# Output sums of a gated recurrence: another place on TensorE and ScalarE

### Which function is being tuned?

```python
def hgrn2_mixer(proj, lb, o_norm_g):
    q, f_raw, inp, gate = jnp.split(proj, 4, axis=-1)
    ...
    f = lb_h + (1.0 - lb_h) * jax.nn.sigmoid(fr)
    log_f = jnp.log(jnp.maximum(f, MIN_FORGET))
    k = 1.0 - f
    o = hgrn2_chunked(heads(q), k, heads(inp), log_f)   # S_t = diag(f_t) S_{t-1} + k_t v_t^T, o_t = S_t^T q_t
    o = o.transpose(0, 2, 1, 3)
    o = rms_norm(o, o_norm_g.reshape(HGRN_HEADS, HGRN_HEAD_DIM))  # per-head norm
    return o.reshape(B, T, HGRN_WIDTH).astype(proj.dtype) * jax.nn.silu(gate)
```

### Which lines change?

On TensorE the output sums of unit i-3 come after the gate projection of unit i, and the sum of squares of unit i-3 comes between the second and the third of the four blocks of the value projection. On ScalarE the square of unit i-3 comes after the exponential of unit i.

```diff
--- before.py
+++ after.py
@@ -1028,8 +1028,6 @@
                 proj(pe, BF_, wf, 0, g)
             else:
                 opm_pe(pe, l, next(fill), BF_)
-            if i >= 3:
-                hg_o_pe(pe, l, i - 3)
             if i < NU:
                 pe.wait_ge(*hold(BG_, "hsgt", (l, i)))
                 proj(pe, BG_, wf, 128, g).then_inc(*up("pe_hFG", (l, i)))
@@ -1038,10 +1036,7 @@
             else:
                 opm_pe(pe, l, next(fill), BG_)
             if i >= 3:
-                k = i - 3
-                pe.wait_ge(*hold(BQ_, "hLnS", (l, k)))
-                pe.wait_ge(*at("hSQ", (l, k)))
-                acc(pe, ps[:, BQ_, :], [(onesb, hg_H(k)["sq"])]).then_inc(*up("pe_hSS", (l, k)))
+                hg_o_pe(pe, l, i - 3)
             if 0 <= i - 2 < NU:
                 k = i - 2
                 H = hg_H(k)
@@ -1064,9 +1059,13 @@
                 pe.wait_ge(*landed(W["qv", l][h]))
                 pe.wait_ge(*hold(BV_, "hvtk", (l, k)))
                 for c in range(4):
+                    if c == 2 and i >= 3:
+                        hg_ss_pe(pe, l, i - 3)
                     ins = acc(pe, ps[:, BV_, c * 128:(c + 1) * 128],
                               [(hT[:, kc, g * GS + c * 128:g * GS + (c + 1) * 128], wq[:, kc, 128:256]) for kc in range(8)])
                 ins.then_inc(*up("pe_hV", (l, k)))
+            elif i >= 3:
+                hg_ss_pe(pe, l, i - 3)
             if 0 <= i - 2 < NU:
                 k = i - 2
                 H = hg_H(k)
@@ -1096,6 +1095,11 @@
                 else:
                     kv_values_pe(pe, 0, i - 10, BG_)
 
+    def hg_ss_pe(pe, l, k):
+        pe.wait_ge(*hold(BQ_, "hLnS", (l, k)))
+        pe.wait_ge(*at("hSQ", (l, k)))
+        acc(pe, ps[:, BQ_, :], [(onesb, hg_H(k)["sq"])]).then_inc(*up("pe_hSS", (l, k)))
+
     def hg_o_pe(pe, l, k):
         H = hg_H(k)
         pe.wait_ge(*hold(BO_, "hr1", (l, k)))
@@ -1109,10 +1113,6 @@
 
     def hg_act(act, l):
         for i in range(NU + 3):
-            if i >= 3:
-                k = i - 3
-                act.wait_ge(*at("pe_hO", (l, k)))
-                act.e.activation(hg_H(k)["sq"], ps[:, BO_, :], AF.Square).then_inc(*up("hSQ", (l, k)))
             if i < NU:
                 fg = hg_FG(i)
                 act.wait_ge(*at("pe_hFG", (l, i)))
@@ -1120,6 +1120,10 @@
                     act.wait_ge(*at("hkk", (l, i - 3)))
                     act.wait_ge(*at("hsgt", (l, i - 3)))
                 act.e.activation(fg, ps[:, BF_:BF_ + 2, :], AF.Exp, scale=-1.0).then_inc(*up("hE1", (l, i)))
+            if i >= 3:
+                k = i - 3
+                act.wait_ge(*at("pe_hO", (l, k)))
+                act.e.activation(hg_H(k)["sq"], ps[:, BO_, :], AF.Square).then_inc(*up("hSQ", (l, k)))
             if 0 <= i - 2 < NU:
                 k = i - 2
                 act.wait_ge(*at("pe_hT", (l, k)))
```

### What does the profiler show before the change?

One profiled execution on the slowest core, in us unless ns is written; L12 is line 12 of the kernel. 1 busy time (PEld: TensorE's weight loads), 2 busy tenths in 40 slices (PEclk: granted clock), 3 DMA queues, 4 the chain that ended last, 5 costly groups with the idle time before them and its releaser, 6 DMA issues.

```text
span 3662.6 us, 54485 instructions; the slowest of 8 cores (3650.4 to 3662.6 us)
## 1 busy us (share of the span) xinstructions
PE 3363.4 (92%) x18920; PEld 1628.6 (44%) x18920; DVE 1492.7 (41%) x2411; ACT 1801.8 (49%) x2783; POOL 780.5 (21%) x947
## 2 busy tenths in 40 slices
PE   3779889999989988999999858999998998899999
PEld 1445434444444433444445423444445554344444
DVE  2546534221456535211155457211246774431222
ACT  3657556224547555244436743443247885554322
POOL 2558501000022101000010032010017883100000
PEclk8989999999999999999999979999999999999999
DMA  6132222442320013343235402343312222133233
GB/s 138 18 41 30 30 31 33 52 56 37 47 30 13 13 18 41 47 58 40 36 45 119 111 12 29 53 58 41 39 24 32 30 30 30 24 41 40 36 41 104
DMA packets 259880, 160.03 MB, mean 44 GB/s; under 512 B 4768, under 2 KB 248736, under 8 KB 259616
## 3 DMA queue, kind: packets, MB, share of 16 engines
q0 software_dynamic: 225888, 116.24, 25.7%
q1 hardware_dynamic: 33728, 40.31, 3.5%
HBM read 255.98 MB, written 16.78 MB: 74 GB/s over the span
## 4 chain that ended last, share of the span: by engine, by line
PE 76%; DVE 8%; ACT 7%; issue 5%; DMA 2%; POOL 1%; DVEq 0%; ACTq 0%; POOLq 0%; SPq 0%
PE ps L429 73%; DVE hT L496 2%; DVE scr L1228 2%; ACT scr L1132 1%; ACT scr L1134 1%; ACT mixT L1122 1%; DVE xT L760 1%; PE ps L1403 1%; POOL scr L1312 1%; ACT scr L1126 1%; DVE mixT L692 1%; ACT scr L670 1%; ACT scr L673 1%; DMA wslot<-wup 1%; PE ps L1404 0%
## 5 line engine op out<-in xcount | busy, mean ns | idle before, releaser
L429 PE MATMUL ps<-hT,wslot 128*128 128x512 bf16 x6944 | 1568.1, 382 | 81.5 <-DVE mixT L692 37.3
L429 PE MATMUL ps<-mixT,wslot 128*128 128x512 bf16 (+1 forms) x4640 | 1071.7, 381 | 40.6 <-DVE xT L760 11.3
L429 PEld LDWEIGHTS ps<-hT,wslot 128*128 128x128 bf16 x6944 | 671.4, 98 | 884.6 <-issue 133.8
L820 DVE TENSOR_TENSOR xT<-ps,xT 128x512 f32<-128x512 f32 x512 | 351.7, 691 | 1191.7 <-PE ps L429 1191.7
L801 ACT ACTIVATE scr<-ps 128x512 f32<-128x512 f32 x512 | 304.8, 595 | 867.4 <-PE ps L429 865.9
L429 PEld LDWEIGHTS ps<-mixT,wslot 128*128 128x128 bf16 x4640 | 454.0, 98 | 597.0 <-issue 68.0
L429 PE MATMUL ps<-scr,wslot 128*128 128x512 bf16 (+1 forms) x1120 | 274.3, 370 | 0.0
L803 ACT ACTIVATE mixT<-scr 128x512 bf16<-128x512 f32 x384 | 241.7, 629 | 36.2 <-ACT scr L801 1.1
L416 POOL DMA_DIRECT2D wslot<-wdn x64 | 56.0, 874 | 734.9 <-PE ps L429 734.9
L416 POOL DMA_DIRECT2D wslot<-wup x64 | 56.2, 879 | 622.5 <-PE ps L429 622.5
L429 PE MATMUL ps<-scr,cstb 128*128 128x512 bf16 x462 | 144.5, 384 | 34.4 <-ACT scr L1503 9.5
(11 more groups left out here) (159 smaller groups left out, 3373.6 us busy)
## 6 DMA issues: line engine op xcount, KB each, us to landing
wslot<-wup POOLq DMA_DIRECT2D x64, 512.0 KB, 6.1
wslot<-wdn POOLq DMA_DIRECT2D x64, 512.0 KB, 6.1
wslot<-win POOLq DMA_DIRECT2D x53, 512.0 KB, 6.5
wslot<-wout POOLq DMA_DIRECT2D x24, 512.0 KB, 6.1
xT<-x SPq DMA_DIRECT2D x8, 1024.0 KB, 24.4
wslot<-wkv POOLq DMA_DIRECT2D x16, 512.0 KB, 6.4
y<-xT SPq DMA_DIRECT2D x6, 1024.0 KB, 4.2
ud<-scr SPq DMA_DIRECT2D x8, 512.0 KB, 6.8
```

What stands on the lines that cost most here:

```text
L429: ins = pe.e.matmul(out, a, b, start=i == 0, stop=i == len(pairs) - 1)
L820: dve.e.tensor_tensor(xT[:, o, gs(g)], ps[:, mlp_bank["dn", l, hp, o, g], :], xT[:, o, gs(g)], ALU.add).then_inc(*up("dnadd", (l, hp, o, g)))
```

### How long did it take before?

| | |
|---|---|
| time, median of 3 runs | 3663.76 us |
| profiled execution, its own time | 3664.24 us |
| its span (slowest core; 3650.4 to 3662.6 us over the cores) | 3662.6 us |
| busy: TensorE, ScalarE, VectorE, GpSimd | 92%, 49%, 41%, 21% of the span |
| stretch 2800 to 2900 us (last layer's recurrence): TensorE, ScalarE, VectorE, GpSimd busy | 91.99, 82.09, 69.98, 82.06 us |
| the same stretch, granted TensorE clock | 1.00 |
| stretch 300 to 400 us (first layer's recurrence): TensorE, ScalarE, VectorE, GpSimd busy | 95.38, 78.64, 67.30, 83.10 us |
| stretch 60 to 440 us, TensorE's waits for L1312 | 7.6 us in 18 waits |

### What did the forecast say?

The prediction took the loop of engines, one turn per 512-token unit (about 9.2 us), as the bound. Turn growth of 22 us plus some 3 us for weight loads gave 3688 us, between 3668 and 3700.

### Did it help?

Change in run time: +0.9%.

The changed kernel takes 3697.5 us (median) against 3663.9 us: 1.009 times as long, 95% interval 1.0076 to 1.0104, 33.6 us slower. In some executions one half of the chip ran at a lower granted clock; the ratios leave those out, for the experiments the profiled execution's own time stands beside the ratio in place of a median, and where the profiled execution is one of them (experiment 3) its figures are those of the other half, cores 0 to 3.

A forecast was written before the change was run, and what follows sets the result against it.

The forecast's parts named there:

- Step 1: TensorE's gate projection, put ahead of the state-copy wait, waits for the gate's product on VectorE: only 0.40 us won.
- Step 2: ScalarE's logarithm starts about 4.3 us after the gate projection starts, instead of 3.49: 0.8 us lost.
- Step 3: One turn of the recurrence loop grows by about 0.4 us, to 9.6.
- Step 4: Both layers: 22 us over some 56 units, plus some 3 us where GpSimd issues a weight load before scaling keys.
- The other side: If the gate projection needn't wait for the gate product, state-copy waits (16.5 and 7.6 us) go: about 3640 us.

The follow-up runs named there:

- experiment 3: The kernel of before with the sum of squares alone moved into the value projection: 1.0047 times before, interval 1.0022 to 1.0072.

### Why was the prediction right, and where its sum was off?

**Main cause.** The change did not take TensorE's wait away but moved it, and made the loop behind it longer. The gate projection overwrites the bank that the gate's product on VectorE reads. Put ahead of the output sums, it waits for that product (29.3 us in 30 turns of the last layer; before, the output sums waited 16.5 us in 22 turns for the copy of the state). That wait closes the loop: of a turn of the last layer, 0.39 us were won at it and 0.73 us lost on the way to it, behind the later logarithm, and the turn grew from 9.21 to 9.57 us. With the gate's product reading another bank (so with other values, but the same work) the loss was made up: 0.9987 times the time before (0.9964 to 1.001), 8.64 to 8.9 us for a plain turn of the last layer instead of 9.57. The same exchange in the kernel of before gave 1.0007 (0.9975 to 1.0039), and its plain turns stayed at 9.21. By the profiled executions the change costs 33.1 us with the gate's own bank (3664.2 to 3697.3) and 4.4 us with the other (3659.0 to 3663.3).

**Step 1, the wait moves to the gate projection and wins only 0.40 us.** Held: counted from the product with the root, the gate projection started at 4.23 us before and at 3.84 after, so 0.39 us. The wait that was covered stood in 22 of the last layer's turns, not once in each, as I had written.

**Step 2, the logarithm for the root comes 0.8 us later.** Held: 4.22 us after the start of the gate projection instead of 3.49, so 0.73 us. I named the square behind the exponential, and the sum of squares behind the square, as the reason. With the square left out and the sum ahead of the value projection, the kernel took 0.9965 times the time before (0.9949 to 0.9982), the logarithm started at 3.50 us, and a turn took 8.85 us. With the square kept and the sum one block earlier in the value projection, the plain turn stayed at 9.57 us, and TensorE waited 0.51 us for the square. So in a plain turn an earlier place wins nothing while the square stands where it does (a load turn fell from 10.29 to 9.84 us, and the kernel took 1.007 times the time before, 1.0041 to 1.0099). Whether the square alone, with the sum left between the blocks, would give the 0.73 us back was not tried; in the changed kernel's trace both come at the same time, the first half of the value projection (2907.68 + 1.06 = 2908.74) and the square (2908.66).

**Step 3, a turn of 9.6 us.** Held: a plain turn grew from 9.21 to 9.57 us in the last layer, and from 8.88 to 9.25 in the first.

**Step 4, the sum: 22 us for 56 turns and 3 us for the load turns.** A load turn is every fourth, in which GpSimd clears a state and issues a weight load ahead of the scaled keys. The sum was sized wrongly, with two errors that go opposite ways and a rest that was left out. The later turns of the first layer and the turns of the last, 50 together, grew by 7.6 + 14.2 = 21.8 us, load turns included, where I had 25. The plain growth was put too high: 0.4 us over 56 turns, where it was 0.36 over these 50. The load turns were put too low: in the last layer six of them grew by 1.08 us instead of 0.36, so 6 x 0.72 = 4.3 us on top there alone, where I had 3 for both layers. I had not seen that the sum of squares now stands behind the scores, and so behind the keys; with the sum alone moved into the value projection, and the output sums left where they were, plain turns grew by 0.05 us and load turns by 0.72, and the kernel took 1.0047 times as long (1.0022 to 1.0072). Left out of my sum were the ends of the two recurrences (3.8 and 2.1 us) and turns 5 to 13 of the first layer (4.0 us), 9.9 us in all. So the growth of 33.6 us stood near the upper end of what I allowed for (4 to 36 us): the loop was right, and the width of the range covered what the sum had not seen.

**Left open.** How much of the 4.0 us in turns 5 to 13 of the first layer is clock and how much waits was not taken apart. The mean granted clock of these turns is 0.92 before and 0.90 to 0.91 after (median over the cores; each is a mean of the two levels, 1.2 and 2.4 GHz). On core 2 of the changed kernel it is 1.00 from 130 to 136 us and 0.72 from 136 to 142 us, in which TensorE had waited 1.96 us for the gate's product; on core 1 it stays at 1.00 although TensorE waited 1.95 us there, so that wait alone doesn't settle it. The place of the sum of squares has a part in it: with that sum alone moved these turns took 114.0 to 115.0 us on cores 0 to 3 (108.0 to 111.6 there before), and with the sum one block earlier in the changed kernel 111.2 instead of 114.8.

Why the ends of the recurrences grew was not tested by itself either. In the changed kernel the output sums stand there behind two output projections instead of one, and the last two multiplications with the gate's product lie 9.48 us apart instead of 8.48. But with the sum of squares alone moved, where this distance is 8.49 us, the end of the last layer was already 1.8 us longer (33.27 instead of 31.44), so the order of the output sums is not the only cause.

**The other side.** I had put it that, if the gate's product ended early enough, the time would come to 3640 us. With that wait taken away by the other bank it came to 3663 us: the next wait in line, for the scaled keys, closed the loop at 8.64 to 8.9 us, and six of the last layer's seven load turns stayed above 10.

### What carries over to other kernels?

When several engines run a software pipeline, a wait covered by moving work ahead of it can come back at the moved work's own wait, as it did here: list what the moved work itself must wait for, then add up one turn around the loop, hand-over by hand-over, before and after. A move that passes one wait also pushes back what stood behind it: here the root's path lost 0.73 us while the wait gained 0.39. An exchange of the bank that a wait protects, made in the changed kernel and in the kernel of before, shows in two runs whether that wait closes the loop.

### What did the runs show of the hardware?

In the changed kernel GpSimd's scaling of the keys takes 1.43 us in load turns and 0.61 to 0.62 us in the others, with the same operands. The timeline of a plain turn that has a load too, and of a load turn (core 2):

```profile
2904.66 0.94 POOL L416 DMA_DIRECT2D wslot<-win  x1
...
2905.67 0.61 POOL L1273 TENSOR_TENSOR scr<-scr 128x256 bf16<-128x256 bf16 x1
2906.09 1.27 DVE L1207 TENSOR_TENSOR_SCAN scr<-cstb,mixT 128x512 f32<-128x512 bf16 x1
2906.32 1.88 POOL L1277 TENSOR_TENSOR scr<-scr 128x512 bf16<-128x512 bf16 x1
...
2923.99 0.20 POOL L1320 MEMSET scr<- 128x128 f32 x1
...
2924.51 0.95 POOL L416 DMA_DIRECT2D wslot<-win  x1 [0.31 <-issue]
...
2925.24 1.26 DVE L1207 TENSOR_TENSOR_SCAN scr<-cstb,mixT 128x512 f32<-128x512 bf16 x1
2925.47 1.43 POOL L1273 TENSOR_TENSOR scr<-scr 128x256 bf16<-128x256 bf16 x1
...
2926.88 1.03 POOL L1277 TENSOR_TENSOR scr<-scr 128x512 bf16<-128x512 bf16 x1
2927.16 0.39 PE L429 MATMUL ps<-scr 128*128 128x64 bf16 x8 [0.62 <-POOL scr L1273]
```

In the load turn the clearing of the state (0.20 us), a wait of 0.31 us and the issue of the load (0.95 us) together push the keys under VectorE's scan, which reads two tensors in SBUF. The issue alone doesn't: in the plain turn it comes early enough that the keys start 0.42 us ahead of the scan. In the load turn the keys end 0.40 us after the scan does. In plain turns it is the next operation, the scaled queries (L1277), that falls under the scan, and takes 1.88 us instead of 1.03; the profile has no wait of TensorE for that one, but 6.4 us of waits for the keys. In the changed kernel with the loads issued behind both, the keys took 0.62 us in a load turn as well, and the turn fell from 10.29 to 9.74 us.

The Trainium skill, page "SBUF — State Buffer", section "Who interferes with whom", says that a VectorE instruction with two inputs in SBUF contends with a GpSimd instruction that reads SBUF, and calls the shared ports an exclusive lock. The trace agrees that GpSimd loses time beside the scan. An outright block for the whole scan it does not show: 0.40 us remain after the scan for an operation that takes 0.62 us alone.

The prediction put the hand-overs from the square to the sum of squares and from that to the logarithm at 0.1 to 0.15 us. With the sum one block earlier, where TensorE waits for the square, they measured 0.15 us from ScalarE to TensorE (2909.18 to 2909.33) and 0.09 us back (2909.71 to 2909.80). In the changed kernel it was 0.10 us from ScalarE to VectorE (2910.69 to 2910.79), 0.15 us from VectorE to TensorE (2904.91 to 2905.06) and 0.26 us from GpSimd to TensorE (2926.90 to 2927.16). The Trainium skill, page "Perfetto Trace Analysis", section "Per-engine timelines", says that the time in which a semaphore's new value reaches the other engines lies outside the span that the profiler reports for an instruction; these gaps, which no row of the profile holds, agree with that.
